# First-layer B matrices and compression key weights asked for later, and the products of B moved to GpSimd

### Which function is being tuned?

```python
# S5: input matrix B, scaled by a factor of the discretisation
bb_re = f_re[..., None] * br - f_im[..., None] * bi
bb_im = f_re[..., None] * bi + f_im[..., None] * br
x_re = jnp.einsum('bsgi,gpi->bsgp', ug, bb_re)
x_im = jnp.einsum('bsgi,gpi->bsgp', ug, bb_im)
# compression of keys
hid = jax.nn.gelu(jnp.einsum('bnlhd,lde->bnhe', blocks, w1))
# stick-breaking attention
z = jnp.einsum('bqhd,bkhd->bhqk', qi, k) * scale
w = jnp.where(causal, jnp.exp(jax.nn.log_sigmoid(z) + after), 0.0)
```

### What was edited?

It does five things. The two B matrices of the first layer are asked for behind chunk 8, no longer behind chunk 3, with a semaphore of their own. The compression's key weights of the first layer are asked for behind chunk 6, no longer behind chunk 4. The first layer's scaled B is made on GpSimd behind the four rotations, by the same functions as the second layer's, no longer on VectorE. In the second layer the split of piece 1 on VectorE stands behind `x_down` and `turned_lo` of the second half. In slot 35 VectorE does the softplus of slot 36 between the two copies of the late gate.

```diff
+B_LATE = 8
-        mats_in = sem("mats_in", 16 * 6)
+        b_in = sem("b_in", 16 * 2)
+        mats_in = sem("mats_in", 16 * 4)
+            def load_b(l):
+                for r, w in enumerate((ssm_b_re, ssm_b_im)):
+                    sp.dma_start(bnat[:, r], row(w, l).rearrange("l (t w) p i -> (w p) (l t) i", w=2))\
+                        .then_inc(b_in.sem, b_in.up(16))
             def load_mats(l):
-                for r, w in enumerate((ssm_b_re, ssm_b_im)):
-                    mat_in(bnat[:, r], row(w, l).rearrange("l (t w) p i -> (w p) (l t) i", w=2))
...
                 load(l, 4)
-                if l == 0:
-                    load_cmp(l, 0)
                 for i in range(5, C_FFN):
                     load(l, i)
+                    if l == 0 and i == 6:
+                        load_cmp(l, 0)
                     if l == 0 and i == 5:
                         sp.wait_ge(setup.sem, 5)
                         load_rows(0)
+                    if l == 0 and i == B_LATE:
+                        load_b(0)
...
                     load_rows(l + 1)
+                    load_b(l + 1)
                     load_mats(l + 1)
...  VectorE
-            def s5_b():
-                v.wait_ge(mats_in.sem, mats_in.at(0, 16 * 6))
-                f, g = (both_planes(tiles_of(e, 0), GCH) for e in (fr, fi))
-                TT(bb[:, :], bnat[:, :], f, ALU.mult)
-                stepped(TT(bbt[:, :], bnat[:, :], g, ALU.mult))
-                TT(bb[:, 0], bb[:, 0], bbt[:, 1], ALU.subtract)
-                TT(bb[:, 1], bb[:, 1], bbt[:, 0], ALU.add).then_inc(b_made.sem, 1)
...
                     x_down(l - 1, 1, 0)
                     turned_lo(l, 1, 0, 0, 0)
-                    split_lo(l, 1)
                     x_down(l - 1, 1, 1)
                     turned_lo(l, 2, 0, 1, JC)
+                    split_lo(l, 1)
...
                 split_lo(l, 8)
-                if l == 0:
-                    s5_b()
                 split_lo(l, 9)
...
+                            if t == 0:
+                                sb_softplus(SB_P[q + 1])
-                    if q in SB_P:
-                        k = SB_P[q]
-                        ...
+                    if q in SB_P and q != GATE_LATE + 1:
+                        sb_softplus(SB_P[q])
...  GpSimd
             def spread_b(l):
                 g.wait_ge(turns_ready.sem, 1)
+                g.wait_ge(b_in.sem, b_in.at(l, 16 * 2))
...
-                if l == 0:
-                    g.wait_ge(b_made.sem, 1)
-                    g.wait_ge(consts_in.sem, 16)
-                    spread(bb, l, 0).then_inc(bx_ready.sem, bx_ready.up())
-                    products_ab(l)
-                    sums_ab()
                 for n, dst in enumerate((kr[:, 0:2, :], kr[:, 2:3, :], qr[:, 0:2, :], qr[:, 2:4, :])):
...
-                    if l == 0 and n == 1:
-                        spread_ab(l)
+                if l == 0:
+                    spread_b(l)
+                    products_ab(l)
+                    sums_ab()
+                    spread_ab(l)
```

More of the change, by code:

```diff
@@ L431, in build @@
         bx_ready = sem("bx_ready", 2)
-        b_made = sem("b_made")
         cx_ready = sem("cx_ready", 2)
@@ L1393, in spread_c @@
             def spread_c():
-                a.wait_ge(mats_in.sem, mats_in.at(0, 16 * 6))
+                a.wait_ge(mats_in.sem, mats_in.at(0, 16 * 4))
                 a.wait_ge(consts_in.sem, 16)
@@ L2084, in s5_scan, with sb_softplus @@
                     ins.then_inc(g5_ready.sem, g5_ready.up())
+                def sb_softplus(k):
+                    v.wait_ge(z_ln.sem, z_ln.at(l, k + 1))
+                    if k:
+                        v.wait_ge(r_done.sem, r_done.at(l, k))
+                    for e in range(2):
+                        ins = STT(sbp[:, e, 0:384], (bA, bB)[e][:, 0:384], 0.0, sbw[k % 2][:, e, 0:384], ALU.max, ALU.add)
+                    ins.then_inc(z_sp.sem, z_sp.up())
                 if l:
@@ L2270, in spread_c @@
             def spread_c(l):
-                g.wait_ge(mats_in.sem, mats_in.at(l, 16 * 6))
+                g.wait_ge(mats_in.sem, mats_in.at(l, 16 * 4))
                 for c, mask in enumerate((K_PAR, K_NPAR)):
```

### Where does the old version spend its time?

The page is one execution under the profiler, slowest core; times in us unless marked ns, Lnnn a source line. Parts: engine busy times, 40 slices in busy tenths (PEclk is TensorE's granted clock), DMA queues, the critical chain, the costliest instruction groups (busy, mean ns, idle before and its releaser), DMA issues.

```text
span 948.6 us, 16008 instructions
## 1 busy us (share of the span) xinstructions
PE 925.0 (98%) x5839; PEld 776.7 (82%) x5839; DVE 708.3 (75%) x1131; ACT 592.2 (62%) x956; POOL 289.2 (30%) x226
## 2 busy tenths in 40 slices
PE   8899999999999999999999999999999999999997
PEld 6889777777778888888879987777787788888886
DVE  6799967665667887898864977766657687777777
ACT  7445776768455765666665467677664566566655
POOL 0433324351420568467101413443316001010010
PEclk9999999999999999999999999999999999999999
DMA  9993433453554755556449844433645456556551
GB/s 221 247 269 98 147 123 132 132 150 129 167 176 138 219 192 193 177 185 213 139 123 264 233 154 134 133 117 106 180 131 178 133 178 207 193 177 205 191 179 45
DMA packets 139559, 159.09 MB, mean 168 GB/s; under 512 B 17153, under 2 KB 106089, under 8 KB 139498
## 3 DMA queue, kind: packets, MB, share of 16 engines
q1 hardware_dynamic: 137960, 156.44, 53.6%
q10 hardware_dynamic: 1538, 1.84, 0.7%
HBM read 154.33 MB, written 1.05 MB: 164 GB/s over the span
## 4 chain that ended last, share of the span: by engine, by line
PE 78%; DVE 9%; ACT 4%; SPq 3%; DMA 2%; issue 2%; ACTq 1%; POOL 0%; DVEq 0%; PEldq 0%; POOLq 0%
PE pj L801 57%; PE bX L801 7%; PE bA L801 6%; PE bB L801 4%; DVE wl L1733 3%; DMA ring<-in_w_in 2%; PE pj L1069 1%; ACT wh L1390 1%; SPq L618 1%; PE pj L1165 1%; SPq L671 1%; DVE gate L1758 1%; DVE s5a L1960 1%; DVE h L1765 1%; SPq L615 1%
## 5 line engine op out<-in xcount | busy, mean ns | idle before, releaser
L1733 DVE TENSOR_TENSOR wl<-ring,wh 128x1024 fp32r<-128x1024 f32 (+1 forms) x276 | 361.4, 1311 | 96.0 <-ACT wh L1390 94.8
L1390 ACT ACTIVATE wh<-ring 128x1024 fp32r<-128x1024 f32 (+1 forms) x276 | 288.2, 1045 | 154.4 <-PE pj L801 112.0
L801 PE MATMUL pj<-h,wh 128*128 128x256 f32 (+1 forms) x1376 | 296.6, 339 | 6.0 <-DVE wl L1733 5.0
L801 PE MATMUL pj<-wh,h 128*128 128x512 f32 (+1 forms) x832 | 259.6, 394 | 2.4 <-DVE h L1765 0.8
L801 PEld LDWEIGHTS pj<-h,wh 128*128 128x128 f32 x1376 | 230.6, 191 | 32.8 <-issue 7.0
L801 PE MATMUL pj<-h,wl 128*128 128x256 f32 x1024 | 189.0, 283 | 0.0
L801 PEld LDWEIGHTS pj<-wh,h 128*128 128x128 f32 x832 | 148.4, 188 | 41.5 <-issue 7.3
L801 PEld LDWEIGHTS pj<-h,wl 128*128 128x128 f32 x1024 | 157.6, 191 | 6.5
L801 PE MATMUL pj<-wl,h 128*128 128x512 f32 (+1 forms) x416 | 159.7, 384 | 0.0
L2422 POOL TENSOR_TENSOR work<-work 128x512 f32<-128x512 f32 x20 | 41.1, 2056 | 260.8 <-DVE work L2198 199.0
L801 PEld LDWEIGHTS pj<-wl,h 128*128 128x128 f32 x416 | 78.1, 188 | 16.3
(11 more groups left out here) (305 smaller groups left out, 1228.8 us busy)
## 6 DMA issues: line engine op xcount, KB each, us to landing
ring<-in_ffn_w_up SPq DMA_DIRECT2D x44, 1024.0 KB, 5.1
ring<-in_w_in SPq DMA_DIRECT2D x40, 1024.0 KB, 5.1
ring<-in_ffn_w_down SPq DMA_DIRECT2D x22, 1024.0 KB, 5.0
ring<-in_w_in SPq DMA_DIRECT2D x16, 512.0 KB, 5.5
ring<-in_w_branch SPq DMA_DIRECT2D x8, 1024.0 KB, 5.3
ring<-in_w_out SPq DMA_DIRECT2D x8, 1024.0 KB, 5.1
ring<-in_w_branch SPq DMA_DIRECT2D x8, 512.0 KB, 6.5
ring<-in_w_in SPq DMA_DIRECT2D x8, 256.0 KB, 3.4
```

Of the source, the lines that this page charges most:

```text
L801: return nc.tensor.matmul(o, a, b, start=start, stop=stop, skip_group_check=True)
L1390: A(dst, src, ACT.Copy).then_inc(w_hi.sem, 1)
L1733: TT(dst, src, hi.bitcast(F32), ALU.subtract).then_inc(w_lo.sem, 1)
```

### How long did it take before?

| | |
|---|---|
| median of 3 runs | 946.89 us (946.54 to 948.06) |
| the profiled execution's own time | 950.34 us |
| its span in the profile | 948.6 us |
| TensorE matmul busy | 925.0 us (98%) |
| TensorE weight load busy | 776.7 us (82%) |
| VectorE busy | 708.3 us (75%) |
| ScalarE busy | 592.2 us (62%) |
| GpSimd busy | 289.2 us (30%) |
| mean granted clock | 0.996 |

### What was predicted before the run?

The prediction took the first layer's opening, up to about 105 us, to bound the kernel where the change acts. It summed 946.9 - 5.3 (earlier chunks) + 4.4 (VectorE slowed by GpSimd) = 946.0 us, range 941.5 to 951.0 us.

### Did it help?

About level: a run takes 0.15% more time than it did.

The changed kernel takes 948.63 us (median of 20 runs, 947.47 to 951.13), the kernel before 947.19 us in the same comparison (20 runs, 946.5 to 949.3). The ratio is 1.0015, with a 95% interval of 1.0008 to 1.0022: slower by about 1.4 us. The profiled execution took 950.63 us, 2.0 us over the median, at a mean granted clock of 0.992, the lowest of the 20 (0.992 to 0.998), and spans 948.9 us; the kernel before was profiled in an execution of 950.34 us, 3.2 us over its median. The two profiles' spans differ by only 0.3 us, so totals are taken from the runs, and the traces are used for where the time went.

A forecast was written before the change was run, and what follows sets the result against it.

The forecast's parts named there:

- if VectorE loses a quarter of GpSimd's 19.4 us, 4.4 to 4.9 us go back: First layer, about 54 to 75 us: VectorE slowed beside GpSimd's some 18 operations; 4.4 us entered the sum as loss.
- half as the way to the slower side: VectorE loses half of GpSimd's 19.4 us in the first layer: 9.7 us go back, giving 951.3 us.
- the products of B as moving from VectorE: First layer: the products of B go from VectorE, where it had idle time, to GpSimd behind the four rotations.
- The early chunks: First layer's opening: chunks 4 to 6 go up to 9.6 us earlier; TensorE's idle time and clock bound the gain at 5.3 us.
- The reorderings: Softplus reordering and later splits in the second layer: no price in the profile rows, counted as nothing.
- The operands of B too late for the transposes: First layer: B operands arrive too late for TensorE's transposes at about 81 us; an alternative way to 951.3 us.

### Why was the prediction wrong?

The forecast was 946.0 us, 0.9 us under the kernel before, with a range of 941.5 to 951.0 us. The time came out at 948.63 us, inside that range and on the other side: 0.15% slower (0.08 to 0.22%). That it stayed in the range is partly luck: two small reorderings, for which the forecast counted nothing, gave 2.9 us back. Without them, if the parts add up, it would have been about 951.5 us.

**The main cause.** The first layer's scaling of B, its products with A and their spreads, put on GpSimd behind the four rotations, run beside the stretch in which VectorE is fully loaded and feeds TensorE, and VectorE's instructions take longer beside them. Two comparisons show what that costs. Moving this work alone, with every transfer where it was before and both reorderings in place, raised the ratio to the kernel before from 0.9969 to 1.0048: 0.79%, or 7.5 us. Leaving the work out, with every transfer where the change puts it, took the changed kernel from 1.0015 to 0.9903 (939.76 us): 1.12%, or 10.6 us, which includes work that the kernel before did too. With B put back altogether (requests and work) and the rest of the change kept, the ratio was 0.9964.

**The step that failed: "if VectorE loses a quarter of GpSimd's 19.4 us, 4.4 to 4.9 us go back".** The mechanism was right and its size was not. GpSimd's work took 17.0 us, close to the forecast. VectorE lost 7.5 us in it, 44%: one sequence, from a rotation to a reciprocal, took 8.25 us before, 15.73 us in the changed kernel and 8.25 us again with GpSimd's work left out. A quarter had no row behind it, and the 4.4 us that entered the sum, less than a quarter of 19.4 (4.9), had no working. The one pair of durations at hand, a subtraction that took 2.16 us beside GpSimd and 0.56 us without, pointed at more. The forecast named half as the way to the slower side, and that is near what happened. The forecast also spoke of the products of B as moving from VectorE; only six of GpSimd's 18 operations did, and the other twelve moved from 35 to 53 us, where VectorE was partly idle (busy for 4.18 of 10 us from 40 to 50 us), into the loaded stretch. No run separates the cost of the six from that of the twelve. The Trainium skill, "SBUF — State Buffer", section "Who interferes with whom", says that a VectorE instruction with two SBUF inputs contends with a GpSimd instruction that reads SBUF; these traces agree, with 1.93 against 6.18 us for the same eight sums.

**What the forecast left out behind the collision.** VectorE's lateness made TensorE wait, and in the profile its granted clock then fell: 0.82 and 0.84 from 60 to 80 us and 0.77 from 90 to 105 us, against 1.00 throughout with GpSimd's work left out. From 60 to 80 us that cost little, as VectorE set the pace: its lag behind the profile without that work was 8.42 us at 73.65 us, and at the softmax of the compressed scores it was still 8.55 us (91.13 against 82.58 us). Another 1.5 us came by 114 us, where the two profiles differ in the clock, and 0.6 us around the start of the second layer; the spans differ by 10.6 us. No run held the clock apart, so its share of the 1.5 us is argued, not shown. The profiled execution had the lowest mean clock of its 20, so in the others the share may be smaller.

**The early chunks: "about 5.3 us".** Not measured by itself. In the profiles VectorE was 6.6 us ahead of the kernel before when GpSimd's work on B began to slow it (53.55 against 60.14 us), and TensorE was busy for all of 30 to 50 us. By the runs, the kernel without GpSimd's work on B stands at 0.9903 and the kernel before with only the two reorderings at 0.9969: 0.66%, or 6.3 us. Both figures also hold what VectorE gains from not scaling B and from GpSimd's work not running beside it before 53 us, so the earlier chunks have only a part of them. With the work on GpSimd in place, asking later was worth 3.1 us: with both requests put back, the ratio was 1.0048 in place of 1.0015.

**The reorderings: "I count nothing for it".** Wrong, by 2.9 us. With the softplus between the copies of the late gate and the split of piece 1 behind the second half, and nothing else, the ratio was 0.9969 (0.9957 to 0.9981). In that trace the lead over the kernel before grows by 0.7 us at the first layer's softplus, by 1.9 us around the start of the second layer (from 1.3 to 3.2 us between 470 and 533 us) and by 0.6 us at the second layer's softplus.

**The operands of B too late for the transposes: "at about 81 us".** It did not happen: GpSimd was done with them at 70.35 us, and TensorE's transposes of them, from 80.63 us, show no wait. A wait of 2.2 us for ScalarE's copy of a transposed part, before 92.65 us, goes back to VectorE: ScalarE makes that copy behind a softmax that waited 6.5 us for VectorE.

**The sum as measured,** one part after the other, from the ratios on 947.2 us: -2.9 for the reorderings (0.9969), +7.5 for the work of B behind the rotations on GpSimd (1.0048), -3.1 for asking later (1.0015); together 0.15%, or +1.4 us (the rounded parts give 1.5). The forecast had 0, +4.4 and -5.3. The steps were measured in this order alone, and the last two are uncertain by some 2 us each. The place of the key weights of the compression is not what decides: put back behind chunk 4, the kernel stood at 1.0027 (1.0017 to 1.0036), no better.

### What carries over to other kernels?

Work moved from VectorE to GpSimd is not off VectorE's path when both read SBUF: find out from the trace what VectorE does at the hour at which GpSimd will run, and charge some 40 to 50% of GpSimd's time where VectorE is full. That figure is an estimate from two traces of this kernel: 7.5 us lost beside 17.0 us of GpSimd's work in the changed kernel, and 7.7 us beside 17.6 us with both requests put back. With the same requests, the scaling of B on VectorE and the rest on GpSimd between the rotations, where VectorE was busy for 4.18 of 10 us in the kernel before, was 0.79% cheaper than all of it on GpSimd behind them. A change with several parts should be priced part by part: here a gain of 0.31% from two small reorderings hid most of the 0.46% that the rest of the change lost.

### What did the runs show of the hardware that was not expected?

The loss went more by the number of VectorE's instructions than by their length. Beside GpSimd's tensor operations of 0.7 to 1.6 us each, eight sums of 64x120 elements went from 1.93 to 6.18 us, 0.53 us more for each (3.2 times); a split of 128x1024 went from 1.23 us to between 1.60 and 1.76 us, 0.37 to 0.53 us more (1.3 to 1.4 times). So short instructions lost most for their length. Beside longer operations of GpSimd the loss of one instruction was larger: with both requests put back, a split took 2.81 us beside an operation of 1.97 us and one of 2.89 us.

GpSimd's writes alone did not hold VectorE up. With the work on B left out, GpSimd's timeline shows two memsets in its place:

```profile
52.81 1.85 POOL L2349 MEMSET gate<- 128x1024 f32 x2
```

VectorE's products at 53.05 and 53.77 us, with both inputs in SBUF, took 0.69 us each in that time, as long as undisturbed. The Trainium skill, "SBUF — State Buffer", section "Who interferes with whom", says the same: a VectorE instruction with two SBUF inputs does not contend with a GpSimd instruction that only writes SBUF. This trace agrees, with 0.69 us for each product.

The two B matrices are 128 KB each, in rows of 64 bytes, and took 3.02 and 6.87 us to issue behind chunk 8, where a request for 512 KB of a chunk took 0.4 to 0.6 us in the kernel before (at 24.85 and 25.28 us). Whether the short rows are the reason is not shown. In the trace no engine waits for a chunk that the queue asked for behind B, but the queue was held for 9.9 us.
